# Folding the sums of squares of three norms from 128 to 64 rows, and stacking their high and low parts in one operand of the ones product

## The chip, the cores and the metric

One core of one Trainium2 chip. The metric is the device time of one execution in microseconds (us), the median of three. TensorE (PE) multiplies matrices, VectorE (DVE) and ScalarE (ACT) do element work, GpSimd (POOL) and SyncE (SP) issue transfers. TensorE's sums land in PSUM banks; the other tiles lie in SBUF, with 128 partitions (rows) each.

## The reference

Two layers of a hybrid token mixer over 512 tokens of width 1024, in float32, and a last norm. Three kinds of norm matter here:

```python
def rmsnorm(x, g):
    xf = x.astype(jnp.float32)
    y = xf * lax.rsqrt(jnp.mean(xf * xf, axis=-1, keepdims=True) + EPS)
    return (y * g.astype(jnp.float32)).astype(x.dtype)

# in hybrid_layer
h = rmsnorm(x, norm_g)                        # width 1024
... split_cols(h @ w_in)                      # cq (256 wide), ckv (128 wide), and others
q_c = rmsnorm(cq, cq_g) @ w_uq                # width 256
kv = rmsnorm(ckv, ckv_g) @ w_ukv              # width 128
```

Beside these stand windowed attention, gated linear attention and latent attention, their gates, and one output projection with a residual add in each layer.

## The kernel before, in words

**Layout.** Activations are kept turned: the features lie on the 128 partitions, the 512 tokens on the free axis. `xt` holds x as 8 such tiles. Every float32 operand of a product is split into a high part (`fp32r`, a rounded float32: ScalarE copies it) and a low part (VectorE subtracts the high part from the value), and a product is three matmuls: high by high, low by high, high by low.

**Pieces.** Each layer's weights are 77 pieces of 128 by 1024. SyncE loads a piece into a ring of 3 `raw` slots, ScalarE writes its high part `w_hi` (`split_hi`, L919), VectorE its low part `w_lo` (`split_lo`, L1240), each into one of 3 slots. TensorE multiplies a piece (`project`, L685) in four quarters, into one of three PSUM banks `ring` or into the four banks `nat`. A slot is written again when TensorE has finished the piece in it.

**The order of work** is a list written out by hand (`make_schedule`): quarters of pieces with named steps between them. Every engine walks the same list and does its own share of each name. `split_hi` stands at the last quarter of a piece (for the piece three on), `split_lo` at its second quarter (for the piece two on). TensorE, VectorE and ScalarE each work through their own queue in order; semaphores (`sum_hi`, `lat_sq_lo`, ...) tie the queues together.

**The three norms.** A norm needs, for each token, a sum over all features, that is over partitions. VectorE adds the squared tiles into `sq_sum` (128 by 512), and TensorE sums over the partitions with a product by a matrix of ones into the bank `aux`, every row of which then holds the sum. `sq_sum` is itself split, so this product is two matmuls: one with `lat_hi`, one with `lat_lo`.

- Width 1024: step `sum_split` (ScalarE L1071, VectorE L1333) splits the sum; step `rms` has the two matmuls L797 and L798. ScalarE then forms a rough rsqrt by Ln and Exp (L924, L926), and VectorE refines it (`refine`, L1223 to L1231). The second operation of `refine` (L1225) reads `aux` and sets it free.
- Width 256 (`latent`, 0) and 128 (`latent`, 1): the split is by ScalarE at the end of piece 7 (L1008, L1011, with the square L1009 between) and by VectorE in step `gla_gate` (L1401, twice). The two matmuls are L819 and L820. Step `latent_norm` refines. TensorE may begin (`latent`, 1) only when `aux` is free again.

Between these, the gated linear attention is set up: step `gla_gate` ends on ScalarE with the high part of the log decay (L1087), step `log_lo` is its low part on VectorE (L1408), step `gla_decay` multiplies both (L813, L814). Then VectorE rotates a query piece (L1604 to L1611), splits a piece, forms `k_dec` (L1377), takes over a query piece (L1634), splits a piece, and refines.

Of the kernel before, what the change touches and what calls it, by code (L numbers as in the profile page):

```python
# [17 lines left out]
F32 = mybir.dt.float32  # L18
F32R = mybir.dt.float32r
ALU = mybir.AluOpType  # L20
ACT = mybir.ActivationFunctionType
# [87 lines left out]
def make_schedule():  # L109
# [3 lines left out]
    def piece(*ps):  # L113
        for p in ps:
            for q in range(4):
                todo.append(("quarter", 4 * p + q))
# [8 lines left out]
    piece(PX)  # L125
    half(PC[0], 0)
# [19 lines left out]
    half(PQA[1], 1)  # L146
    half(PQB[0], 0)
# [160 lines left out]
def build_hybrid_trunk(nc, x_t, pieces, params, alpha, tables, consts, final_g, out, k_rope_dram, ends_dram):  # L308
    with ExitStack() as ctx:
# [67 lines left out]
        lat_rstd = merged[:, 6, :]  # L377
        state = merged[:, 0:4, :].rearrange("p a (c j v) -> p (a c) j v", c=2, j=2)
# [64 lines left out]
        warm_set = sig("warm_set", 0)  # L443
        sum_hi, sum_lo = sig("sum_hi", 1), sig("sum_lo", 1)
# [159 lines left out]
        def _(pe):  # L604
# [172 lines left out]
            for layer in range(DEPTH):  # L777
                u = 0
                for name, i in SCHEDULE:
# [11 lines left out]
                    if (name, i) == ("rms", 0):  # L791
# [5 lines left out]
                        pe.matmul(aux[:, :], ones_r[:, :], lat_hi[:, 1, :], start=True, stop=False)  # L797
                        mm = pe.matmul(aux[:, :], ones_r[:, :], lat_lo[:, 1, :], start=False, stop=True)  # L798
# [17 lines left out]
                    elif name == "latent":  # L816
                        aux_bank(layer, u)
                        pe.wait_ge(lat_sq_lo.sem, lat_sq_lo.at(layer, i + 1))
                        pe.matmul(aux[:, :], ones_r[:, :], lat_hi[:, 2 * i, :], start=True, stop=False)  # L819
                        mm = pe.matmul(aux[:, :], ones_r[:, :], lat_lo[:, 2 * i, :], start=False, stop=True)  # L820
# [91 lines left out]
        def _(act):  # L912
# [65 lines left out]
            for layer in range(DEPTH):  # L978
                u = 0
                for name, i in SCHEDULE:  # L980
# [5 lines left out]
                    elif name == "quarter" and i % 4 == 3:  # L986
# [18 lines left out]
                        if p == PC[2]:  # L1005
                            act.wait_ge(proj_free.sem, proj_free.at(layer, by_dve(first_output(p) + 1)))
                            act.wait_ge(lat_acc.sem, lat_acc.at(layer, 1))
                            nc.scalar.activation(lat_hi[:, 0, :], sq_sum, ACT.Copy).then_inc(lat_sq_hi.sem, 1)  # L1008
                            nc.scalar.activation(sq[0], latent[:, 2, :], ACT.Square).then_inc(lat_sq.sem, 1)  # L1009
                            act.wait_ge(lat_sq.sem, lat_sq.at(layer, 3))  # L1010
                            nc.scalar.activation(lat_hi[:, 2, :], sq[0], ACT.Copy).then_inc(lat_sq_hi.sem, 1)  # L1011
# [57 lines left out]
                    elif name == "sum_split":  # L1069
                        act.wait_ge(x_acc.sem, x_acc.at(layer, LATE))  # L1070
                        nc.scalar.activation(lat_hi[:, 1, :], sq_sum, ACT.Copy).then_inc(sum_hi.sem, 1)  # L1071
# [3 lines left out]
                    elif name == "gla_gate":  # L1075
# [11 lines left out]
                        nc.scalar.activation(log_hi, log_a, ACT.Copy).then_inc(log_hi_set.sem, 1)  # L1087
                    elif name == "gla_decay":
# [118 lines left out]
        def _(dve):  # L1207
# [110 lines left out]
            for layer in range(DEPTH):  # L1318
                u = 0
                for name, i in SCHEDULE:  # L1320
# [10 lines left out]
                    elif name == "sum_split":  # L1331
                        dve.wait_ge(sum_hi.sem, sum_hi.at(layer, 1))
                        nc.vector.tensor_tensor(lat_lo[:, 1, :], sq_sum, lat_hi[:, 1, :].bitcast(F32),  # L1333
                                                ALU.subtract).then_inc(sum_lo.sem, 1)
                    elif name == "rms":
# [61 lines left out]
                    elif name == "gla_gate":  # L1397

                        for n, squares in enumerate((sq_sum, sq[0])):
# [430 lines left out]
```

## Time and profile before

| | us |
|---|---|
| Median of 3 runs | 922.91 |
| Lowest and highest | 922.06 and 924.48 |
| The profiled execution's own time | 922.0 |
| Its span, from the first to the last instruction | 920.2 |
| TensorE busy | 913.2 (99%) |
| VectorE busy | 612.1 (67%) |
| ScalarE busy | 391.1 (43%) |

The mean granted clock of TensorE is 0.999. A matmul's length in the timeline is longer than its turn, since matmuls overlap: what one matmul costs a busy TensorE is the distance from its start to the next one's start. The same holds for operations of VectorE and ScalarE that follow each other without a wait, whose lengths overlap by about 0.1 us.

### The profile page before, as it was taken

How to read it: one execution, taken by the hardware profiler on the slowest of the kernel's cores; microseconds unless marked ns; L12 is line 12 of the kernel's file. 1: busy time of each engine (PE TensorE's matmuls, PEld its weight loads, DVE VectorE, ACT ScalarE, POOL GpSimd, SP SyncE). 2: the span in 40 equal slices, each digit the busy share in tenths (PEclk: the TensorE clock that was granted, in tenths of full speed). 3: DMA queues.
4: the chain of work that ended last, by engine and by line, in shares of the span. 5: the costliest groups of instructions: out<-in, count | busy, mean ns of one | idle time of the engine just before them, and what ended most of it. 6: DMA issues, size and time to landing. Idle time of an engine off the chain costs nothing.

```text
span 920.2 us, 13047 instructions
## 1 busy us (share of the span) xinstructions
PE 913.2 (99%) x5064; PEld 750.8 (82%) x5064; DVE 612.1 (67%) x1014; ACT 391.1 (43%) x724; POOL 31.9 (3%) x68
## 2 busy tenths in 40 slices
PE   9999999999999999999999999999999999999997
PEld 7988888888888777888889888888888887778886
DVE  7886468338656877575458855664567668876834
ACT  7463344225543455332444523442363435463324
POOL 0000000000000001000000000000000000100000
PEclk9999999999999999999999999999999999999999
DMA  8434325232534345422233433243245333454542
GB/s 295 132 98 127 115 70 160 94 110 80 153 114 133 93 132 161 138 91 92 92 115 96 124 92 115 71 160 108 76 115 163 100 115 115 131 148 135 152 123 91
DMA packets 47101, 111.02 MB, mean 121 GB/s; under 512 B 12784, under 2 KB 15744, under 8 KB 46912
## 3 DMA queue, kind: packets, MB, share of 16 engines
q1 hardware_dynamic: 40928, 100.66, 34.8%
q10 hardware_dynamic: 4064, 5.33, 2.2%
q0 software_dynamic: 2048, 4.20, 1.6%
q8 instruction: 40, 0.66, 0.3%
q14 instruction: 21, 0.17, 0.1%
HBM read 85.43 MB, written 2.24 MB: 95 GB/s over the span
## 4 chain that ended last, share of the span: by engine, by line
PE 97%; DVE 1%; DMA 1%; SPq 1%; ACT 0%; issue 0%; DVEq 0%
PE ring L685 75%; PE nat L685 9%; PE nat L879 3%; PE aux L902 2%; PE nat L858 1%; PE nat L700 1%; PE nat L699 1%; PE nat L701 1%; DMA raw<-pieces 1%; PE ring L700 1%; PE ring L699 1%; PE ring L701 1%; PE nat L763 1%; DVE merged L1218 1%; PE nat L842 0%; PE nat L830 0%
## 5 line engine op out<-in xcount | busy, mean ns | idle before, releaser
L685 PE MATMUL ring<-act_hi,w_hi 128*128 128x512 f32 x784 | 307.5, 392 | 0.0
L685 PE MATMUL ring<-act_lo,w_hi 128*128 128x512 f32 x784 | 305.4, 390 | 0.0
L685 PE MATMUL ring<-act_hi,w_lo 128*128 128x512 f32 x784 | 305.2, 389 | 0.0
L919 ACT ACTIVATE w_hi<-raw 128x1024 fp32r<-128x1024 f32 x152 | 161.7, 1064 | 331.8 <-PE ring L685 265.2
L1240 DVE TENSOR_TENSOR w_lo<-raw,w_hi 128x1024 fp32r<-128x1024 f32 x152 | 184.5, 1216 | 97.0 <-ACT w_hi L919 96.8
L685 PEld LDWEIGHTS ring<-act_hi,w_hi 128*128 128x128 f32 x784 | 147.2, 188 | 37.2 <-issue 7.3
L685 PEld LDWEIGHTS ring<-act_hi,w_lo 128*128 128x128 f32 x784 | 147.2, 188 | 31.0
L685 PEld LDWEIGHTS ring<-act_lo,w_hi 128*128 128x128 f32 x784 | 147.2, 188 | 29.8
L1595 DVE SCALAR_TENSOR_TENSOR gates<-ring,rstd 128x512 f32<-128x512 f32 x72 | 49.4, 686 | 78.8 <-PE ring L685 78.5
L685 PE MATMUL ring<-y_hi,w_hi 128*128 128x512 f32 x192 | 74.9, 390 | 0.0
L685 PE MATMUL ring<-y_hi,w_lo 128*128 128x512 f32 x192 | 74.7, 389 | 0.0
L685 PE MATMUL ring<-y_lo,w_hi 128*128 128x512 f32 x192 | 74.7, 389 | 0.0
L1067 ACT ACTIVATE gates<-gates 128x512 f32<-128x512 f32 x72 | 45.1, 626 | 17.8 <-DVE gates L1595 17.8
L685 PE MATMUL nat<-w_hi,act_hi 128*128 128x512 f32 (+1 forms) x128 | 48.0, 375 | 0.1
L685 PE MATMUL nat<-w_lo,act_hi 128*128 128x512 f32 (+1 forms) x128 | 47.8, 374 | 0.0
L685 PE MATMUL nat<-w_hi,act_lo 128*128 128x512 f32 (+1 forms) x128 | 47.8, 374 | 0.0
L1137 ACT ACTIVATE work<-nat,neg_top 128x256 f32<-128x256 f32 (+3 forms) x48 | 24.6, 530 | 42.4 <-DVE neg_top L1520 42.4
L685 PEld LDWEIGHTS ring<-y_hi,w_hi 128*128 128x128 f32 x192 | 36.0, 188 | 8.1 <-issue 0.7
L685 PEld LDWEIGHTS ring<-y_hi,w_lo 128*128 128x128 f32 x192 | 36.1, 188 | 7.6
L685 PEld LDWEIGHTS ring<-y_lo,w_hi 128*128 128x128 f32 x192 | 36.0, 188 | 7.3
L510 POOL DMA_DIRECT2D bank_g<-work x40 | 19.8, 502 | 612.9 <-DVE work L1459 354.1
L1649 DVE SCALAR_TENSOR_TENSOR gates<-gates,ring 128x512 f32<-128x512 f32 x32 | 22.0, 686 | 9.0 <-PE ring L685 8.9
(231 smaller groups left out, 1035.9 us busy)
## 6 DMA issues: line engine op xcount, KB each, us to landing
raw<-pieces SPq DMA_DIRECT2D x152, 512.0 KB, 3.5
bank_g<-work SPq DMA_DIRECT2D x80, 64.0 KB, 2.7
lat<-work SPq DMA_DIRECT2D x48, 64.0 KB, 2.7
bank_g<-work POOLq DMA_DIRECT2D x40, 64.0 KB, 2.5
bank_g<-work ACTq DMA_DIRECT2D x40, 64.0 KB, 3.3
xt<-x_t SPq DMA_DIRECT2D x8, 256.0 KB, 4.9
bank_a<-work SPq DMA_DIRECT2D x32, 64.0 KB, 2.0
bank_g<-bank_a SPq DMA_DIRECT2D x16, 128.0 KB, 4.0
```

Of the source, the lines that this page charges most:

```text
L510: engine.dma_start(dst[32 * j:32 * j + 32, S * i:S * i + S], work[32 * i:32 * i + 32, 3 + j, :]).then_inc(placed.sem, 16)
L685: mm = pe.matmul(dst, stationary, moving, start=start and i == 0, stop=stop and i == 2)
L699: pe.matmul(bank, act_hi[:, k, ts], w_hi[:, slot, cols], start=k == 0, stop=False)
L700: pe.matmul(bank, act_lo[:, k, ts], w_hi[:, slot, cols], start=False, stop=False)
L701: return pe.matmul(bank, act_hi[:, k, ts], w_lo[:, slot, cols], start=False, stop=k == KT - 1)
L879: mm = pe.matmul(nat[a][:, col:col + n], q, k, start=part == 0, stop=part == 2)
L919: nc.scalar.activation(w_hi[:, n % HL, :], raw[:, n % RAW, :], ACT.Copy).then_inc(hi_split.sem, 1)
L1067: nc.scalar.activation(gates[:, j if j >= 4 else 8 + j, :], gates[:, j, :], ACT.Tanh).then_inc(gate_tanh.sem, 1)
L1137: one = nc.scalar.activation(prob[a][:, keys], nat[a][:, keys], ACT.Exp, scale=C_SCALE, bias=neg_top[:, i % 2, 4 * n + a:4 * n + a + 1], a ...
L1240: nc.vector.tensor_tensor(w_lo[:, n % HL, :], raw[:, n % RAW, :], w_hi[:, n % HL, :].bitcast(F32), ALU.subtract).then_inc(lo_split.sem, 1)
L1595: nc.vector.scalar_tensor_tensor(gates[:, j, :], res, 0.5, rstd[:, :], ALU.mult, ALU.mult).then_inc(proj_free.sem, 1)
L1649: nc.vector.scalar_tensor_tensor(merged[:, j, :] if b == 0 else tile, tile, 1.0, z, ALU.add, ALU.mult).then_inc(proj_free.sem, 1)
```

## The change

All three sums of squares are folded before they are split. ScalarE copies the upper 64 rows of the sum to the lower 64 partitions of a spare tile (`merged`, 7, for the sums of widths 1024 and 256, `merged`, 1, for width 128), VectorE adds them to the lower 64 rows in place, ScalarE writes the high part of these 64 rows into rows 0 to 63 of `lat_hi`, and VectorE writes the low part into rows 64 to 127 of the same tile. One matmul by the ones then sums both parts. For width 1024 the two added operations are a new step `sum_fold` behind piece 0; for the other two, copies and adds take the places of the old splits, the high parts come at the end of ScalarE's share of `gla_gate`, and the low parts in a new step `latent_sums` behind piece 9.

```diff
@@ make_schedule
     piece(PX)
+    step(("sum_fold", 0))
     half(PC[0], 0)
     step(("sum_split", 0))
@@
     step(("log_lo", 0))
     half(PQA[1], 1)
+    step(("latent_sums", 0))
     half(PQB[0], 0)
     step(("gla_decay", 0), ("k_dec", 0))
@@ tiles
+        low, high = slice(0, 64), slice(64, 128)
+        sum_upper, lat_upper = merged[low, 7, :], (merged[low, 7, :], merged[low, 1, :])
@@ TensorE, rms
-                        pe.matmul(aux[:, :], ones_r[:, :], lat_hi[:, 1, :], start=True, stop=False)
-                        mm = pe.matmul(aux[:, :], ones_r[:, :], lat_lo[:, 1, :], start=False, stop=True)
+                        mm = pe.matmul(aux[:, :], ones_r[:, :], lat_hi[:, 1, :], start=True, stop=True)
@@ TensorE, latent
-                        pe.matmul(aux[:, :], ones_r[:, :], lat_hi[:, 2 * i, :], start=True, stop=False)
-                        mm = pe.matmul(aux[:, :], ones_r[:, :], lat_lo[:, 2 * i, :], start=False, stop=True)
+                        mm = pe.matmul(aux[:, :], ones_r[:, :], lat_hi[:, 2 * i, :], start=True, stop=True)
@@ ScalarE, last quarter of piece 7
-                            nc.scalar.activation(lat_hi[:, 0, :], sq_sum, ACT.Copy).then_inc(lat_sq_hi.sem, 1)
+                            act.wait_ge(sum_folded.sem, sum_folded.at(layer, 1))
+                            nc.scalar.activation(lat_upper[0], sq_sum[high, :], ACT.Copy).then_inc(lat_moved.sem, 1)
                             nc.scalar.activation(sq[0], latent[:, 2, :], ACT.Square).then_inc(lat_sq.sem, 1)
                             act.wait_ge(lat_sq.sem, lat_sq.at(layer, 3))
-                            nc.scalar.activation(lat_hi[:, 2, :], sq[0], ACT.Copy).then_inc(lat_sq_hi.sem, 1)
+                            nc.scalar.activation(lat_upper[1], sq[0][high, :], ACT.Copy).then_inc(lat_moved.sem, 1)
@@ ScalarE
                     elif name == "sum_split":
+                        act.wait_ge(sum_folded.sem, sum_folded.at(layer, 1))
+                        nc.scalar.activation(lat_hi[low, 1, :], sq_sum[low, :], ACT.Copy).then_inc(sum_hi.sem, 1)
+                    elif name == "sum_fold":
                         act.wait_ge(x_acc.sem, x_acc.at(layer, LATE))
-                        nc.scalar.activation(lat_hi[:, 1, :], sq_sum, ACT.Copy).then_inc(sum_hi.sem, 1)
+                        if layer > 0:
+                            act.wait_ge(merge_lo.sem, merge_lo.at(layer - 1, KT))
+                        else:
+                            act.wait_ge(proj_done.sem, proj_done.at(0, 0))
+                        nc.scalar.activation(sum_upper, sq_sum[high, :], ACT.Copy).then_inc(sum_moved.sem, 1)
@@ ScalarE, end of gla_gate
                         nc.scalar.activation(log_hi, log_a, ACT.Copy).then_inc(log_hi_set.sem, 1)
+                        for n, summed in enumerate((sq_sum, sq[0])):
+                            act.wait_ge(lat_folded.sem, lat_folded.at(layer, n + 1))
+                            nc.scalar.activation(lat_hi[low, 2 * n, :], summed[low, :], ACT.Copy).then_inc(lat_sq_hi.sem, 1)
@@ VectorE
                     elif name == "sum_split":
                         dve.wait_ge(sum_hi.sem, sum_hi.at(layer, 1))
-                        nc.vector.tensor_tensor(lat_lo[:, 1, :], sq_sum, lat_hi[:, 1, :].bitcast(F32),
+                        nc.vector.tensor_tensor(lat_hi[high, 1, :], sq_sum[low, :], lat_hi[low, 1, :].bitcast(F32),
                                                 ALU.subtract).then_inc(sum_lo.sem, 1)
+                    elif name == "sum_fold":
+                        dve.wait_ge(sum_moved.sem, sum_moved.at(layer, 1))
+                        nc.vector.tensor_tensor(sq_sum[low, :], sq_sum[low, :], sum_upper, ALU.add).then_inc(sum_folded.sem, 1)
@@ VectorE, gla_gate
-                        for n, squares in enumerate((sq_sum, sq[0])):
-                            dve.wait_ge(lat_sq_hi.sem, lat_sq_hi.at(layer, n + 1))
-                            nc.vector.tensor_tensor(lat_lo[:, 2 * n, :], squares, lat_hi[:, 2 * n, :].bitcast(F32),
-                                                    ALU.subtract).then_inc(lat_sq_lo.sem, 1)
+                        for n, summed in enumerate((sq_sum, sq[0])):
+                            dve.wait_ge(lat_moved.sem, lat_moved.at(layer, n + 1))
+                            nc.vector.tensor_tensor(summed[low, :], summed[low, :], lat_upper[n], ALU.add).then_inc(lat_folded.sem, 1)
@@ VectorE
+                    elif name == "latent_sums":
+                        for n, summed in enumerate((sq_sum, sq[0])):
+                            dve.wait_ge(lat_sq_hi.sem, lat_sq_hi.at(layer, n + 1))
+                            nc.vector.tensor_tensor(lat_hi[high, 2 * n, :], summed[low, :], lat_hi[low, 2 * n, :].bitcast(F32),
+                                                    ALU.subtract).then_inc(lat_sq_lo.sem, 1)
```

The rows of instructions that follow are given by engine, in the order of its queue, as line, operation, tiles and partitions by elements. The changed kernel has 15 more lines ahead of VectorE's part, so `split_lo` is L1240 before and L1255 in the change.

**VectorE, start of layer 0**, from the last square added (`merged<-merged`) to the low parts of pieces 3, 4 and 5 (`w_lo<-raw,w_hi`). Before:

```order
L1218 TENSOR_TENSOR merged<-merged 128x512 [waits x_acc,x_sq] x7
L1326 TENSOR_SCALAR neg_sink<-par_all 128x8
L1328 MEMSET y_hi 128x512
L1330 MEMSET bank_a 64x128
L1240 TENSOR_TENSOR w_lo<-raw,w_hi 128x1024 [waits hi_split]
L1333 TENSOR_TENSOR lat<-merged,lat 128x512 [waits sum_hi]
L1240 TENSOR_TENSOR w_lo<-raw,w_hi 128x1024 [waits hi_split] x2
```

and in the change:

```order
L1233 TENSOR_TENSOR merged<-merged 128x512 [waits x_acc,x_sq] x7
L1341 TENSOR_SCALAR neg_sink<-par_all 128x8
L1343 MEMSET y_hi 128x512
L1345 MEMSET bank_a 64x128
L1352 TENSOR_TENSOR merged<-merged 64x512 [waits sum_moved]
L1255 TENSOR_TENSOR w_lo<-raw,w_hi 128x1024 [waits hi_split]
L1348 TENSOR_TENSOR lat<-merged,lat 64x512 [waits sum_hi]
L1255 TENSOR_TENSOR w_lo<-raw,w_hi 128x1024 [waits hi_split] x2
```

The fold (L1352), which waits for ScalarE's copy, stands ahead of the low part of piece 3; the low part of the sum (L1348) stays behind it.

**ScalarE, latent stage**, around the high part of the log decay (`y_hi<-gates`), to the high parts of pieces 11 and 12 (`w_hi<-raw`). Before:

```order
L1082 ACTIVATE gates<-gates 128x1024 [waits gla_soft]
L1085 ACTIVATE later_r<-bank_a 128x128 [waits setup_loaded]
L1087 ACTIVATE y_hi<-gates 128x1024 [waits gate_log]
L919 ACTIVATE w_hi<-raw 128x1024 [waits proj_done,raw_loaded2]
L919 ACTIVATE w_hi<-raw 128x1024 [waits proj_done,raw_loaded0]
```

and in the change:

```order
L1097 ACTIVATE later_r<-bank_a 128x128 [waits setup_loaded]
L1099 ACTIVATE y_hi<-gates 128x1024 [waits gate_log]
L1102 ACTIVATE lat<-merged 64x512 [waits lat_folded] x2
L923 ACTIVATE w_hi<-raw 128x1024 [waits proj_done,raw_loaded2]
L923 ACTIVATE w_hi<-raw 128x1024 [waits proj_done,raw_loaded0]
```

Two copies (L1102) now stand between the high part of the log decay and the high part of piece 11.

**VectorE, latent stage**, from the low part of the log decay (`y_lo<-gates,y_hi`) to the second operation of `refine`. Before:

```order
L1408 TENSOR_TENSOR y_lo<-gates,y_hi 128x1024 [waits log_hi_set]
L1604 TENSOR_TENSOR work<-ring,gates 128x512 [waits proj_done]
...
L1611 TENSOR_TENSOR work<-work 128x512
L1240 TENSOR_TENSOR w_lo<-raw,w_hi 128x1024 [waits hi_split]
L1377 SCALAR_TENSOR_TENSOR bank_g<-nat,rstd_nat,gates 128x256 [waits v_a_set,dec_set]
...
L1634 SCALAR_TENSOR_TENSOR bank_g<-ring,rstd 128x512 [waits proj_done]
L1240 TENSOR_TENSOR w_lo<-raw,w_hi 128x1024 [waits hi_split]
L1223 TENSOR_TENSOR y_pre<-merged 128x512 [waits rough_set]
L1225 SCALAR_TENSOR_TENSOR y_pre<-aux,y_pre 128x512 [waits newton]
```

and in the change:

```order
L1430 TENSOR_TENSOR y_lo<-gates,y_hi 128x1024 [waits log_hi_set]
L1626 TENSOR_TENSOR work<-ring,gates 128x512 [waits proj_done]
...
L1633 TENSOR_TENSOR work<-work 128x512
L1426 TENSOR_TENSOR lat<-merged,lat 64x512 [waits lat_sq_hi] x2
L1255 TENSOR_TENSOR w_lo<-raw,w_hi 128x1024 [waits hi_split]
L1395 SCALAR_TENSOR_TENSOR bank_g<-nat,rstd_nat,gates 128x256 [waits v_a_set,dec_set]
...
L1656 SCALAR_TENSOR_TENSOR bank_g<-ring,rstd 128x512 [waits proj_done]
L1255 TENSOR_TENSOR w_lo<-raw,w_hi 128x1024 [waits hi_split]
L1238 TENSOR_TENSOR y_pre<-merged 128x512 [waits rough_set]
L1240 SCALAR_TENSOR_TENSOR y_pre<-aux,y_pre 128x512 [waits newton]
```

The two subtractions (L1426), before ahead of the log decay (L1401), now stand behind the query rotation (L1604 to L1611, in the change L1626 to L1633) and ahead of the low part of piece 12, of `k_dec` and of `refine`; two adds (L1419) have their old place.

## Rows read from the trace of the kernel before

**Rows 1.** The page: busy time and instructions of each engine; the last chain by engine.

```profile
PE 913.2 (99%) x5064; PEld 750.8 (82%) x5064; DVE 612.1 (67%) x1014; ACT 391.1 (43%) x724; POOL 31.9 (3%) x68
...
PE 97%; DVE 1%; DMA 1%; SPq 1%; ACT 0%; issue 0%; DVEq 0%
```

**Rows 2.** Timeline, TensorE, latent stage, layer 0: start, length (us), line, operands, [idle before <-releaser].

```profile
62.26 0.28 PE L813 MATMUL nat<-y_hi,later_r 128*128 128x256 f32 x1
...
65.97 0.39 PE L819 MATMUL aux<-lat,ones_r 128*128 128x512 f32 x1
...
66.43 0.40 PE L685 MATMUL ring<-act_hi,w_hi 128*128 128x512 f32 x1
...
71.89 0.39 PE L819 MATMUL aux<-lat,ones_r 128*128 128x512 f32 x1
...
72.35 0.40 PE L685 MATMUL nat<-w_hi,act_hi 128*128 128x512 f32 x1
```

**Rows 3.** Timeline, ScalarE, start of layer 0.

```profile
21.44 0.63 ACT L1071 ACTIVATE lat<-merged 128x512 fp32r<-128x512 f32 x1
```

**Rows 4.** Timeline, VectorE, start of layer 0.

```profile
22.08 1.15 DVE L1240 TENSOR_TENSOR w_lo<-raw,w_hi 128x1024 fp32r<-128x1024 f32 x1
```

**Rows 5.** Timeline, TensorE's matmuls, start of layer 0.

```profile
22.83 0.39 PE L685 MATMUL ring<-act_hi,w_lo 128*128 128x512 f32 x1
23.29 0.46 PE L685 MATMUL nat<-w_hi,act_hi 128*128 128x432 f32 x1
23.59 0.36 PE L685 MATMUL nat<-w_hi,act_lo 128*128 128x432 f32 x1
```

**Rows 6.** Timeline, TensorE's weight loads, start of layer 0.

```profile
23.28 0.19 PEld L685 LDWEIGHTS nat<-w_hi,act_hi 128*128 128x128 f32 x1 [0.49 <-DVE w_lo L1240]
```

**Rows 7.** Timeline, VectorE, start of layer 1.

```profile
467.15 2.29 DVE L1240 TENSOR_TENSOR w_lo<-raw,w_hi 128x1024 fp32r<-128x1024 f32 x2
```

**Rows 8.** Timeline, TensorE, start of layer 1.

```profile
477.01 0.35 PE L685 MATMUL nat<-w_hi,act_hi 128*128 128x432 f32 x1
```

**Rows 9.** Timeline, ScalarE, latent stage, layer 0.

```profile
47.47 1.28 ACT L1060 ACTIVATE y_hi<-merged 32x512 fp32r<-32x512 f32 x2 [2.44 <-DVE merged L1392]
...
49.75 0.62 ACT L1008 ACTIVATE lat<-merged 128x512 fp32r<-128x512 f32 x1
50.27 0.62 ACT L1009 ACTIVATE merged<-gates 128x512 f32<-128x512 f32 x1
...
56.33 1.06 ACT L1087 ACTIVATE y_hi<-gates 128x1024 fp32r<-128x1024 f32 x1 [1.36 <-DVE gates L1404]
57.29 1.04 ACT L919 ACTIVATE w_hi<-raw 128x1024 fp32r<-128x1024 f32 x1
```

**Rows 10.** Timeline, VectorE, latent stage, layer 0.

```profile
58.37 1.23 DVE L1240 TENSOR_TENSOR w_lo<-raw,w_hi 128x1024 fp32r<-128x1024 f32 x1 [2.08 <-ACT w_hi L919]
59.51 1.22 DVE L1408 TENSOR_TENSOR y_lo<-gates,y_hi 128x1024 fp32r<-128x1024 f32 x1
...
63.77 0.68 DVE L1611 TENSOR_TENSOR work<-work 128x512 f32<-128x512 f32 x1
64.37 1.22 DVE L1240 TENSOR_TENSOR w_lo<-raw,w_hi 128x1024 fp32r<-128x1024 f32 x1
...
67.67 1.22 DVE L1240 TENSOR_TENSOR w_lo<-raw,w_hi 128x1024 fp32r<-128x1024 f32 x1
69.58 0.69 DVE L1223 TENSOR_TENSOR y_pre<-merged 128x512 f32<-128x512 f32 x1 [0.69 <-ACT merged L926]
70.31 0.69 DVE L1225 SCALAR_TENSOR_TENSOR y_pre<-aux,y_pre 128x512 f32<-128x512 f32 x1
```

**Rows 11.** Timeline, VectorE, operations on halves of the partitions, layer 0.

```profile
31.77 0.68 DVE L1347 TENSOR_TENSOR work<-ring,gates 64x512 f32<-64x512 f32 x1
32.47 0.69 DVE L1348 TENSOR_TENSOR work<-ring,gates 64x512 f32<-64x512 f32 x1
33.08 0.69 DVE L1349 TENSOR_TENSOR work<-ring,gates 64x512 f32<-64x512 f32 x1
```

More of the change, by code:

```diff
@@ L443, in build_hybrid_trunk @@
         warm_set = sig("warm_set", 0)
+        sum_moved, sum_folded = sig("sum_moved", 1), sig("sum_folded", 1)
+        lat_moved, lat_folded = sig("lat_moved", 2), sig("lat_folded", 2)
         sum_hi, sum_lo = sig("sum_hi", 1), sig("sum_lo", 1)
```

## The prediction, made before the change was run

> **What bounds the kernel now.** I read the page first. TensorE is busy for 913.2 us and the chain that ended last is TensorE for 97% [rows 1]. So only two things move the time: the work on TensorE, and the moments at which it stands still. The timeline of TensorE in the first third of each layer shows matmuls without gaps, but for one place. In layer 0 the matmul at 22.83 is followed 0.46 us later by the first of piece 3 [rows 5], where the pace is about 0.23; its weight load starts at 23.28 and had waited for `w_lo` [rows 6], which VectorE finished at 22.08 + 1.15 = 23.23 [rows 4]. That gives the hand-over from VectorE to TensorE, 0.05 us, and the cost of starting again: the next matmul comes 0.30 us later [rows 5], where 432 columns at that pace need 0.23 x 432 / 512 = 0.19.
>
> **TensorE's work.** Three norms in two layers lose one matmul each, so 6 go, as the operand's 128 rows hold both parts. The two ones products of (`latent`, 0) take from 65.97 to 66.43, so 0.23 us each [rows 2]; the pair of `rms` has the same shape. **Term 1: 6 x 0.23 = 1.38 us less.** The Trainium skill (TensorE: Matmul & The Clock Gate, Back-to-back issue gap) gives about 131 ns for a sustained matmul of 512 columns. By it the term would be an estimated 0.8; the rows at hand say 0.23 each, and I go by them.
>
> **Prices of the added operations.** ScalarE's copy of 32 rows is half of a pair of 1.28 us, so as long as the 0.62 of 128 rows; copies that follow each other take 50.27 - 49.75 = 0.52 [rows 9]. VectorE's operation on 64 rows takes 0.68 to 0.69, like that on 128 [rows 10, 11]. Halving the rows saves them nothing. Two neighbours in one half of the partitions start 0.61 apart, two that change halves 0.70 [rows 11]: the overlap is lost. The Trainium skill (VectorE: DVE Perf Modes, Two Vector instructions with no wait between them) has this as a rule: an instruction whose input or output starts in another quadrant than the last one's begins only when all earlier ones have finished. Term 3 has two such places.
>
> **Start of layer 0.** ScalarE's copy of the upper half can start where the old split did, at 21.44, and ends at 22.07 [rows 3]; its waits for TensorE were met long before. VectorE adds from 22.11 (0.04 for the hand-over, as from 57.29 + 1.04 = 58.33 to 58.37 [rows 9, 10]) and, 0.61 later, may begin the low part of piece 3: 22.72 instead of 22.08 [rows 4]. TensorE already waits for exactly that tile. **Term 2: 0.64 us more**, once. Behind it ScalarE's high parts of the sum and of piece 4 come 1.5 us later or less, and the low part of piece 4 ends near 25.8; TensorE wants it 24 matmuls of 0.20 after 23.9, near 28.7, so nothing is added. In layer 1 the fold lies in the same place, but the low part of piece 3 ends at 469.44 [rows 7] and TensorE begins piece 3 at 477.01 [rows 8]: hidden with 7 us to spare.
>
> **Latent stage, both layers.** I move the times of layer 0; all of them hang on TensorE's end of piece 6, so they shift together with it. ScalarE's copies of upper halves take the place of the old high parts, and VectorE's adds that of the old low parts: nothing moves up to the log decay. Behind its high part ScalarE has two new copies, 2 x 0.52 = 1.04, and piece 11's high part goes from 57.29 to 58.33 [rows 9]. VectorE works without a pause from 58.37 to 67.67 + 1.14 = 68.81 (1.14 is the distance of 58.37 and 59.51) [rows 10], so it all shifts:
>
> - Low part of piece 11 at 59.41. Low part of the log decay at 60.55, done at 61.77. TensorE wants it at 62.26 [rows 2], its weight load one matmul earlier, near 62.03: met, with 0.2 to spare.
> - Last rotation at 63.77 + 1.04 = 64.81, done at 65.49. The first subtraction writes to the upper half, so it starts behind that end: 65.51 to 66.20. TensorE's product (`latent`, 0), due at 65.97 [rows 2], waits for it: weight load at 66.25, matmul at 66.26, the next at 66.56. That was 66.43 [rows 2]. The matmul saved there is gone and 0.13 more.
> - Second subtraction 66.12 to 66.81; piece 12's low part, back in the lower half, at 66.82 instead of 64.37 [rows 10]: all behind is 2.45 later. Piece 13's at 70.12, `refine` at 70.12 + 1.14 = 71.26. Before, `refine` stood idle until 69.58 for ScalarE [rows 10]; now VectorE itself is late. Its second operation comes 0.73 later (70.31 - 69.58) [rows 10], at 71.99, done at 72.68; it frees `aux`.
> - TensorE wants `aux` for (`latent`, 1) at 71.89 + 0.13 = 72.02 and gets it at 72.73. Its next matmul starts at 72.74 + 0.30 = 73.04, before it was 72.35 [rows 2]. **Term 3: 0.69 more in a layer, the two latent matmuls already taken off.**
>
> With the matmul of `rms` (0.23 less) a layer stands at +0.46, two at +0.92. What else is late costs nothing, since TensorE needs 24 x 0.227 = 5.4 us for a piece: the low part of piece 12 is done at 68.0 and `k_dec` before 70.2, both wanted at 73.0; piece 13's is done at 71.3 and wanted at 78.5. SyncE issues the loads of pieces 15 and 16 behind the low parts of 12 and 13, 2.45 us later than before, three pieces ahead of their use. Without this cover each would cost what it is late.
>
> **Sum.** 0.64 + 0.92 = 1.56 us more (term 1 is in it: 1.38 less against 2.94 of stalls). The profiled execution took 922.0, so 923.6 by it; it lies 0.9 under the median of 922.91. I forecast for the median: 922.9 + 1.6 = **924.5 us**. A difference under 0.3%, 2.8 us, is about what a measurement of this kernel can't tell from none.
>
> **Bounds.** The fold at the start: from 0 (if the low part of piece 3 could pass it, which an ordered queue excludes) to 0.69 + 0.04 = 0.73. ScalarE's two copies: 1.04 if they overlap as rows 9 show, 2 x 0.66 = 1.32 if each stands alone. The latent stalls move one for one with it, so a layer is between +0.26 (no overlap lost at the two changes of halves, 0.2 less) and +0.74.
>
> **Rivals.**
>
> - *All is hidden in the latent stage* (a chance of 0.13). If the stretch on VectorE has 1 us of room that I don't see, TensorE never waits for a sum or for `aux`: 922.9 + 0.64 - 1.38 = 922.2, and 921.5 if the start hides its fold too. For it: TensorE waits nowhere there now. Against it: there is no idle time on VectorE from 58.37 up to 68.8, and `refine` has only 71.89 - 0.23 - 71.00 = 0.66 us before TensorE wants `aux` [rows 2, 10].
> - *A third stall, and slower* (0.12). If the queue reaches the low part of the log decay more than 0.2 us later than I have it, TensorE stops at `gla_decay` too, and ScalarE's exponentials, which form the decays for `k_dec`, start late as well. Then `k_dec`, `refine` and `aux` are late by the same amount again. From 0.6 us more in a layer on (for instance two stand-alone copies, 0.28, and 0.1 more at each of three or four hand-overs) the sum is 1.56 + 1.2 = 2.8, and the kernel is over 0.3% slower: 925.7 to 927. For it: the margin is 0.2 us. Against it: the waits on this path are met well before, and such waits cost nothing in rows 9 and 10.
> - *The change removes nothing.* The order of the changed kernel has single ones products, so this is out; what stays possible is that TensorE's work falls and its time does not, which is my forecast.
>
> **How the numbers follow.** The forecast has 0.75. Its bounds are 922.9 + 0.64 + 2 x 0.26 = 924.1 and 922.9 + 0.73 + 1.48 = 925.1, and the runs shown lie 1.6 above and 0.9 below their median, of which a median keeps about half: 923.3 to 925.9. To leave out no more than 2 in 10, the range reaches to the hidden case (922.2, with half of its scatter) and half into the slower one: 921.7 to 926.2. Faster by over 0.3% (under 920.1) needs more than the whole of term 1: 0.02. Slower by over 0.3% (above 925.7) is most of the second rival: 0.11. Within: 0.87.
>
> **What would show it.** In the changed profile: 6 matmuls fewer. TensorE's first matmul of piece 3 in layer 0 near 23.9 with `w_lo` of VectorE as its releaser; none at 477. The low part of piece 12 directly behind two 64-row subtractions, and two waits of TensorE in each layer, one of 0.3 us for `lat` and one of 0.7 us for VectorE's second operation of `refine`. If these waits are missing the first rival holds; a wait at `gla_decay` is the second. A fall of more than 1.4 us would mean that something outside TensorE's own queue sets the end, and the reading of the page is wrong.

## The result, and the profile after

The changed kernel takes 923.95 us (median of 22 runs, 923.46 to 924.57) against 922.29 us for the kernel before (22 runs, 921.82 to 924.48), measured together. The ratio is 1.0018, with a 95% interval from 1.0012 to 1.0024: 1.7 us slower, in an interval from 1.1 to 2.2 us. The difference is real and small. The forecast was 1.6 us more, and no difference over 0.3%. In the table of experiments below, one execution of e1 (2376.5 us) and one of e2 (1015.6 us, at a lower granted clock of 0.85) lie far outside; the medians of 11 runs are hardly moved by them.

From the page of the changed kernel, the answers to [rows 1]:

```profile
PE 913.0 (99%) x5058; PEld 749.6 (81%) x5058; DVE 616.2 (67%) x1020; ACT 394.7 (43%) x730; POOL 31.8 (3%) x68
...
PE 90%; DVE 6%; ACT 1%; issue 1%; DMA 1%; SPq 1%; DVEq 0%; ACTq 0%
```

TensorE has 6 matmuls less, and is still busy or waiting from end to end. The chain that ended last now runs through VectorE for 6% of the span, where it was 1%. The view of waits names the places: who on TensorE waited for whom, total us, how often, the longest.

```profile
PE aux L778 <- DVE merged L1272: 1.2, 1, 1.2
PE nat L691 <- DVE w_lo L1255: 1.1, 1, 1.1
PE aux L824 <- DVE y_pre L1240: 0.9, 2, 0.5
PE aux L824 <- DVE lat L1426: 0.4, 2, 0.2
```

The first row is the warm-up, as before. The same view of the kernel before has only that row. The wait for `w_lo` was there already, but short (the next matmul came 0.46 us later instead of 0.23 [rows 5]); now it is 1.1 us. The two waits at L824 are new, and both come once in the latent stage of each layer. I take them in the order of time.

**Start of layer 0.** VectorE's timeline, to set beside [rows 4]:

```profile
20.35 1.49 DVE L1233 TENSOR_TENSOR merged<-merged 128x512 f32<-128x512 f32 x2
...
22.55 0.68 DVE L1352 TENSOR_TENSOR merged<-merged 64x512 f32<-64x512 f32 x1
23.16 1.21 DVE L1255 TENSOR_TENSOR w_lo<-raw,w_hi 128x1024 fp32r<-128x1024 f32 x1
```

and TensorE's, to set beside [rows 5]:

```profile
22.91 0.39 PE L691 MATMUL ring<-act_hi,w_lo 128*128 128x512 f32 x1
24.43 0.46 PE L691 MATMUL nat<-w_hi,act_hi 128*128 128x432 f32 x1 [1.13 <-DVE w_lo L1255]
24.73 0.35 PE L691 MATMUL nat<-w_hi,act_lo 128*128 128x432 f32 x1
```

The fold (L1352) stands between the last square and the low part of piece 3 (L1255), 0.61 us ahead of it. That tile is done at 23.16 + 1.21 = 24.37 (23.23 before), and TensorE's first matmul of piece 3 follows at 24.43. Before it was 23.29, so this is 1.14 us later and not 0.64. Of it, 0.43 us is not the fold: the last square is added at 20.35 + 1.49 = 21.84 here and at 21.41 in the execution before. From the end of that add to the start of the low part it is 1.32 us now and 0.67 before [rows 4], 0.65 more, and the low part itself takes 1.21 us instead of 1.15. So the fold costs 0.71 us in this timeline. The experiments below show that the time of the last square differs from one execution to the next.

**Start of layer 1.** VectorE again, the place of [rows 7]:

```profile
468.82 1.15 DVE L1255 TENSOR_TENSOR w_lo<-raw,w_hi 128x1024 fp32r<-128x1024 f32 x1
469.89 0.67 DVE L1352 TENSOR_TENSOR merged<-merged 64x512 f32<-64x512 f32 x1
470.49 1.21 DVE L1255 TENSOR_TENSOR w_lo<-raw,w_hi 128x1024 fp32r<-128x1024 f32 x1
```

The low part of piece 3 is done at 471.70, and the view of waits has no wait of TensorE there: hidden, as forecast.

**Latent stage.** The timelines of layer 0 are 0.88 us later than before (TensorE reaches the log decay's product at 63.14 instead of 62.26 [rows 2]); this much is to be taken off. ScalarE:

```profile
49.66 1.06 ACT L923 ACTIVATE w_hi<-raw 128x1024 fp32r<-128x1024 f32 x1
50.75 0.63 ACT L1013 ACTIVATE merged<-merged 64x512 f32<-64x512 f32 x1
51.41 0.63 ACT L1014 ACTIVATE merged<-gates 128x512 f32<-128x512 f32 x1
52.07 0.63 ACT L1016 ACTIVATE merged<-merged 64x512 f32<-64x512 f32 x1
...
57.20 1.06 ACT L1099 ACTIVATE y_hi<-gates 128x1024 fp32r<-128x1024 f32 x1 [1.21 <-DVE gates L1421]
58.17 1.13 ACT L1102 ACTIVATE lat<-merged 64x512 fp32r<-64x512 f32 x2
59.20 1.04 ACT L923 ACTIVATE w_hi<-raw 128x1024 fp32r<-128x1024 f32 x1
```

VectorE:

```profile
60.28 1.23 DVE L1255 TENSOR_TENSOR w_lo<-raw,w_hi 128x1024 fp32r<-128x1024 f32 x1 [3.12 <-ACT w_hi L923]
61.43 1.22 DVE L1430 TENSOR_TENSOR y_lo<-gates,y_hi 128x1024 fp32r<-128x1024 f32 x1
...
65.68 0.69 DVE L1633 TENSOR_TENSOR work<-work 128x512 f32<-128x512 f32 x1
66.40 1.29 DVE L1426 TENSOR_TENSOR lat<-merged,lat 64x512 fp32r<-64x512 f32 x2
67.72 1.23 DVE L1255 TENSOR_TENSOR w_lo<-raw,w_hi 128x1024 fp32r<-128x1024 f32 x1
...
71.03 1.22 DVE L1255 TENSOR_TENSOR w_lo<-raw,w_hi 128x1024 fp32r<-128x1024 f32 x1
72.16 0.69 DVE L1238 TENSOR_TENSOR y_pre<-merged 128x512 f32<-128x512 f32 x1
72.88 0.69 DVE L1240 SCALAR_TENSOR_TENSOR y_pre<-aux,y_pre 128x512 f32<-128x512 f32 x1
```

TensorE:

```profile
63.14 0.28 PE L818 MATMUL nat<-y_hi,later_r 128*128 128x256 f32 x1
...
67.23 0.47 PE L824 MATMUL aux<-lat,ones_r 128*128 128x512 f32 x1 [0.22 <-DVE lat L1426]
67.54 0.39 PE L691 MATMUL ring<-act_hi,w_hi 128*128 128x512 f32 x1
...
73.63 0.50 PE L824 MATMUL aux<-lat,ones_r 128*128 128x512 f32 x1 [0.44 <-DVE y_pre L1240]
73.97 0.40 PE L691 MATMUL nat<-w_hi,act_hi 128*128 128x512 f32 x1
```

and the weight load of the first latent product:

```profile
67.20 0.19 PEld L824 LDWEIGHTS aux<-lat,ones_r 128*128 128x128 f32 x1 [0.61 <-issue]
```

The high part of piece 11 starts 59.20 - 57.29 - 0.88 = 1.03 us late behind two new copies (L1102), and VectorE's queue with it: 60.28 - 58.37 - 0.88 = 1.03 [rows 10]. The two subtractions (L1426) put another 1.4 us ahead of piece 12's low part (67.72 - 64.37 - 0.88 = 2.47). `refine` begins at 72.16 with no idle time ahead of it, where it had 0.69 us before [rows 10]; its second operation ends at 73.57, and TensorE, which wanted `aux` 0.44 us earlier, starts at 73.63. Its next matmul comes at 73.97, where 72.35 + 0.88 = 73.23 would be as before: 0.74 us lost, the saved matmuls already in it.

### The profile page after: what moved, and what is told of

It is laid out like the page before. It is cut to its first block, busy times and chain, and to the rows that moved or that the text cites. A ratio compares the mean times of both kernels' runs of the same rounds, so it can differ in the third digit from the quotient of the medians.

```text
span 922.4 us, 13049 instructions
## 1 busy us (share of the span) xinstructions
PE 913.0 (99%) x5058; PEld 749.6 (81%) x5058; DVE 616.2 (67%) x1020; ACT 394.7 (43%) x730; POOL 31.8 (3%) x68
## 4 chain that ended last, share of the span: by engine, by line
PE 90%; DVE 6%; ACT 1%; issue 1%; DMA 1%; SPq 1%; DVEq 0%; ACTq 0%
PE ring L691 69%; PE nat L691 9%; PE nat L883 3%; PE aux L906 2%; DVE w_lo L1255 2%; PE nat L862 1%; PE nat L707 1%; PE nat L705 1%; PE nat L706 1%; DMA raw<-pieces 1%; PE ring L707 1%; PE ring L705 1%; PE ring L706 1%; PE nat L769 1%; ACT w_hi L923 1%
## 5 line engine op out<-in xcount | busy, mean ns | idle before, releaser
L1255 DVE TENSOR_TENSOR w_lo<-raw,w_hi 128x1024 fp32r<-128x1024 f32 x152 | 184.6, 1216 | 97.0 <-ACT w_hi L923 96.8
```

The lines of the kernel that those rows point to most:

```text
L1255: nc.vector.tensor_tensor(w_lo[:, n % HL, :], raw[:, n % RAW, :], w_hi[:, n % HL, :].bitcast(F32), ALU.subtract).then_inc(lo_split.sem, 1)
```

## The experiments

Each kernel was timed in 5 rounds against the kernel before on the same chip. The fourth column of numbers is the difference of the medians, and what my terms give for it. The last column is taken from the traces alone: the span less the start of TensorE's first matmul of piece 3, compared with the kernel before. For the kernel before this is 920.2 - 23.29 = 896.9 us [rows 5], and for the changed kernel 922.4 - 24.43 = 898.0 us, so +1.1. It leaves out what happens ahead of piece 3, the fold with it.

| Run | Median, us | Before, us | Ratio (95% interval) | Difference, us: measured, by the terms | From piece 3 on, us: start of piece 3, difference |
|---|---|---|---|---|---|
| e1_no_low_products | 920.71 | 922.30 | 0.9983 (0.9974 to 0.9992) | -1.6, -1.4 | 23.55, -1.5 |
| e2_only_rms | 922.55 | 922.30 | 1.0002 (0.9993 to 1.0012) | +0.25, +0.2 | 24.72, -0.5 |
| e3_only_latent | 923.68 | 922.30 | 1.0016 (1.0007 to 1.0025) | +1.4, +1.4 | 23.38, +1.4 |
| e4_copies_ahead | 921.88 | 922.30 | 0.9998 (0.9989 to 1.0007) | -0.4, -0.5 | 24.45, -1.1 |
| e5_latent_hidden | 921.71 | 922.22 | 0.9995 (0.9986 to 1.0003) | -0.5, -0.7 | 24.21, -1.4 |
| e6_start_hidden | 923.34 | 922.22 | 1.0012 (1.0004 to 1.0021) | +1.1, +0.9 | 23.63, +1.2 |
| e7_all_hidden | 920.93 | 922.22 | 0.9985 (0.9976 to 0.9994) | -1.3, -1.4 | 24.08, -1.4 |
| e8_copies_twice | 925.97 | 922.22 | 1.0051 (1.0039 to 1.0064) | +3.75, +3.6 | 23.82, +3.1 |
| e9_setup_behind | 920.25 | 922.18 | 0.9979 (0.9970 to 0.9988) | -1.9, -1.6 to -1.9 | 22.87, -1.4 |
| e10_sums_early | 921.59 | 922.18 | 0.9992 (0.9983 to 1.0002) | -0.6, -0.7 | 24.54, -1.5 |

An interval here is about 0.8 us to either side, as wide as most of the terms. (e8 has only 5 executions, from 925.68 to 928.54 us, and an interval of 1.1 us; the others have 11.) A single one of these kernels therefore settles little by its median. What carries the argument is that nine medians lie within 0.25 us of one sum, that e9 is at the edge of the range given for it, and that the waits which a kernel should have or lose are the ones in its trace.

The last column separates the two theories that follow better than the medians do. Theory A is that of the forecast: 0.64 us for the fold at the start, the rest in the latent stage. Theory B takes the 1.1 us by which piece 3 starts later in the changed kernel's profile as the price of the fold. From piece 3 on, the changed kernel loses 1.1 us, where A has 0.92 and B about 0.5. What is left of the difference of the medians is the start: 0.6 to 0.9 us in the six kernels that have the fold ahead of piece 3 (the change, e2, e4, e5, e8, e10), and -0.1 to 0.1 us in the four that have not and keep the set-up there (e1, e3, e6, e7). So the fold costs about 0.75 us, by this estimate.

**What a matmul is worth (e1).** The low parts' matmuls are left out of the kernel before, and with them the low parts of three sums:

```diff
-pe.matmul(aux[:, :], ones_r[:, :], lat_hi[:, 1, :], start=True, stop=False)
-mm = pe.matmul(aux[:, :], ones_r[:, :], lat_lo[:, 1, :], start=False, stop=True)
+mm = pe.matmul(aux[:, :], ones_r[:, :], lat_hi[:, 1, :], start=True, stop=True)
```

and the same for `lat_hi[:, 2 * i, :]`.

> This is the kernel before with only the matmuls of the low parts of the three ones products left out (6 in all; the sums lose their low parts, all operations of ScalarE and VectorE stay). Theory A (each such matmul is worth its pace of 0.23 us on a TensorE that never waits there): 1.38 us under the kernel before, about 920.9. Theory B (a matmul is worth less, since the weight load of the next one sets the pace): 0.8 us less or nothing.

1.6 us less. The interval excludes that they are worth nothing; 0.8 us is just inside it, but the trace has 1.5 us less from piece 3 on, and the pace of 0.23 in [rows 2] gives 1.4. The whole gain that the change could have is this.

**One half of the change alone (e2, e3).** e2 keeps the fold for width 1024 and has the latent norms as before; e3 is the reverse. Extracts:

```diff
 e2, against the change
-nc.scalar.activation(lat_upper[0], sq_sum[high, :], ACT.Copy).then_inc(lat_moved.sem, 1)
+nc.scalar.activation(lat_hi[:, 0, :], sq_sum, ACT.Copy).then_inc(lat_sq_hi.sem, 1)
...
 e3, against the change
-    step(("sum_fold", 0))
...
-                        mm = pe.matmul(aux[:, :], ones_r[:, :], lat_hi[:, 1, :], start=True, stop=True)
+                        pe.matmul(aux[:, :], ones_r[:, :], lat_hi[:, 1, :], start=True, stop=False)
+                        mm = pe.matmul(aux[:, :], ones_r[:, :], lat_lo[:, 1, :], start=False, stop=True)
```

> The change for the norm of width 1024 alone; the two latent norms as before. Theory A (the fold at the start of layer 0 holds the low part of piece 3 back by 0.64 us, two matmuls saved): +0.64 - 0.46 = +0.2 us over the kernel before. Theory B (the start costs the 1.1 us by which TensorE's piece 3 starts later in the changed kernel's profile, the latent stage the small rest): +1.1 - 0.46 = +0.65 us.

> The change for the two latent norms alone; width 1024 as before, so nothing is folded at the start. Theory A (0.69 us more in each layer): +1.4 us over the kernel before. Theory B (start 1.1, the rest in the latent stage): about +1.0 us.

+0.25 and +1.4 us. Theory B, that the start costs 1.1 us, takes +0.65 and +1.0; the medians lie with theory A in both, by 0.4 us, which the intervals alone would not decide. The traces do: e3 loses 1.4 us from piece 3 on, where B has 1.0. The two halves add up to 1.63 us, the whole was 1.66. The latent stage is where the time went.

**Which of the added operations delays `aux` (e4, e10, e5).** e4 moves ScalarE's copies ahead of the high part of the log decay, where it stood idle for 1.36 us [rows 9]:

```diff
+                        for n, summed in enumerate((sq_sum, sq[0])):
+                            act.wait_ge(lat_folded.sem, lat_folded.at(layer, n + 1))
+                            nc.scalar.activation(lat_hi[low, 2 * n, :], summed[low, :], ACT.Copy).then_inc(lat_sq_hi.sem, 1)
                         act.wait_ge(gate_log.sem, gate_log.at(layer, 1))
                         nc.scalar.activation(log_hi, log_a, ACT.Copy).then_inc(log_hi_set.sem, 1)
```

e10 moves VectorE's subtractions instead, and e5 does both:

```diff
-    step(("rope_k", 0), ("gla_gate", 0))
+    step(("rope_k", 0), ("gla_gate", 0), ("latent_sums", 0))
...
-    step(("latent_sums", 0))
```

> The changed kernel with ScalarE's two latent high parts ahead of the high part of the log decay, where ScalarE stands idle, instead of behind it. Theory A (VectorE's queue is then 1.03 us earlier: no wait at the first latent product, and at the second one aux comes at 72.59 instead of 73.62, next matmul 0.33 us under the kernel before instead of 0.69 over it): 0.64 + 2 x (-0.33 - 0.23) = -0.5 us against the kernel before, 2.1 under the change. Rival C (TensorE's waits come from the two subtractions in front of k_dec and refine alone, not from ScalarE's copies): 0 to 0.3 us under the change.

> The changed kernel with only VectorE's latent low parts moved, directly behind its log decay; ScalarE's copies stay behind the high part of the log decay. Theory A (the subtractions lie in the time in which VectorE waits for the high part of piece 11 anyway, so VectorE's queue is 1.04 us late instead of 2.45; refine then frees aux 0.1 us before TensorE's weight load wants it): no wait of TensorE in the latent stage, 0.64 - 1.38 = -0.74 us against the kernel before, 2.4 under the change, like the version with both moved. Rival F (ScalarE's copies by themselves are enough to delay aux): a wait of 0.3 us or more in each layer, -0.1 us or more against the kernel before.

> The changed kernel with ScalarE's two latent high parts ahead of the high part of the log decay, and VectorE's two latent low parts directly behind its log decay, where it stands idle for 2 us. Theory A (no wait is left in the latent stage): 0.64 - 6 x 0.23 = -0.74 us against the kernel before. If aux or k_dec were late for another reason, a wait would stay and the time would be near that of the copies alone moved, -0.5 us or more.

-0.4, -0.6 and -0.5 us against the kernel before, so 2.1 to 2.3 us under the change. Rival C (the subtractions alone) would have left e4 within 0.3 us of the change's time, and falls. Rival F (the copies alone) would have left e10 at -0.1 us or more. The interval of e10 reaches from -1.6 to +0.2 us and doesn't exclude that; its view of waits has no wait in the latent stage, and its time from piece 3 on is that of e5, so F falls too. One move is enough, or nearly: `aux` is in time once VectorE's queue is no more than about 1.35 us late (the 0.69 us of idle time ahead of `refine` and the 0.66 us behind it). e10 is 1.04 us late and e4 1.4, and in e4 a rest is there, 0.17 us in a layer:

```profile
72.34 0.39 PE L691 MATMUL ring<-act_hi,w_lo 128*128 128x512 f32 x1
72.63 0.50 PE L824 MATMUL aux<-lat,ones_r 128*128 128x512 f32 x1
72.97 0.39 PE L691 MATMUL nat<-w_hi,act_hi 128*128 128x512 f32 x1
```

The starts are 0.29 and 0.34 us apart instead of 0.23. VectorE in e10, with the subtractions in what was its idle time, and in e5:

```profile
58.94 1.29 DVE L1425 TENSOR_TENSOR lat<-merged,lat 64x512 fp32r<-64x512 f32 x2 [1.65 <-ACT lat L1101]
60.41 1.23 DVE L1254 TENSOR_TENSOR w_lo<-raw,w_hi 128x1024 fp32r<-128x1024 f32 x1 [0.18 <-ACT w_hi L922]
...
69.71 1.22 DVE L1254 TENSOR_TENSOR w_lo<-raw,w_hi 128x1024 fp32r<-128x1024 f32 x1
70.84 0.69 DVE L1237 TENSOR_TENSOR y_pre<-merged 128x512 f32<-128x512 f32 x1
```

```profile
56.99 1.29 DVE L1425 TENSOR_TENSOR lat<-merged,lat 64x512 fp32r<-64x512 f32 x2
59.03 1.23 DVE L1254 TENSOR_TENSOR w_lo<-raw,w_hi 128x1024 fp32r<-128x1024 f32 x1 [0.76 <-ACT w_hi L922]
...
68.34 1.22 DVE L1254 TENSOR_TENSOR w_lo<-raw,w_hi 128x1024 fp32r<-128x1024 f32 x1
70.23 0.69 DVE L1237 TENSOR_TENSOR y_pre<-merged 128x512 f32<-128x512 f32 x1 [0.68 <-ACT merged L929]
```

In e10 the subtractions wait for ScalarE's copies, and piece 11's low part follows 1.47 us behind their start, since it has to wait for its high part anyway. In e5 `refine` again has 0.68 us of idle time ahead of it, as before the change.

**The start (e6, e7).** The fold stands behind the low part of piece 3, the split behind the second half of piece 1:

```diff
     piece(PX)
-    step(("sum_fold", 0))
     half(PC[0], 0)
-    step(("sum_split", 0))
+    step(("sum_fold", 0))
     half(PC[0], 1)
+    step(("sum_split", 0))
     piece(PC[1])
```

e7 has this and both moves of e5.

> The changed kernel with the fold of the first sum behind the low part of piece 3, and the split behind the second half of piece 1 (both steps half a piece later). Theory A: the 0.64 us at the start go, +0.92 us is left against the kernel before. Theory B (the start cost 1.1 us): +0.5 us is left. Rival: the sum is ready too late for its ones product, and the wait moves there: no gain against the change.

> The changed kernel with both rearrangements: fold behind the low part of piece 3, latent high parts ahead of the high part of the log decay, latent low parts behind the log decay. Theory A (all that is added lies beside TensorE's work): 6 matmuls less and nothing more, -1.38 us against the kernel before, about 920.9. It would then be the fastest of the three versions. Otherwise a wait of TensorE is left and shows in its timeline.

e6 is 0.5 us under the change, and e7 0.8 under e5, which differs from it by this move alone. Theory A has 0.64 for both, theory B 1.1. With everything that was added out of TensorE's way, e7 is 1.3 us under the kernel before (1.4 by its trace from piece 3 on) and 3.0 us under the change: that is the size of the 6 matmuls. Still it has a wait of 0.8 us at piece 3, beside the warm-up and one for the first high parts of x:

```profile
PE aux L777 <- DVE merged L1271: 1.2, 1, 1.2
PE nat L690 <- DVE w_lo L1254: 0.8, 1, 0.8
PE ring L745 <- ACT act_hi L956: 0.5, 1, 0.5
```

**Is the chain right, or only the sum (e8).** Each of the two copies of ScalarE is preceded by another of the same size:

```diff
                             act.wait_ge(lat_folded.sem, lat_folded.at(layer, n + 1))
+                            nc.scalar.activation(lat_upper[n], summed[low, :], ACT.Copy)
                             nc.scalar.activation(lat_hi[low, 2 * n, :], summed[low, :], ACT.Copy).then_inc(lat_sq_hi.sem, 1)
```

> The changed kernel with each of ScalarE's two latent copies preceded by another copy of the same size to a spare tile, so that high part and low part of piece 11 come 2 x 0.52 = 1.04 us later. Theory A (what TensorE waits for is the end of one chain on VectorE, so the delay counts once in a layer, although the low part of the log decay is then late for its product too): +2.1 us over the change, +3.6 over the kernel before. Rival D (a third stall at the log decay's product comes on top): 2 x (1.04 + 0.8) = +3.7 over the change.

2.1 us over the change by the medians, 2.0 by the traces from piece 3 on: 1.04 in a layer, counted once. The waits of TensorE in e8:

```profile
PE aux L778 <- DVE merged L1273: 1.2, 1, 1.2
PE nat L818 <- DVE y_lo L1431: 1.1, 2, 0.5
PE aux L824 <- DVE lat L1427: 1.0, 2, 0.5
PE aux L824 <- DVE y_pre L1241: 0.9, 2, 0.5
PE nat L691 <- DVE w_lo L1256: 0.5, 1, 0.5
```

The margin at the log decay's product is used up and a third wait appears (L818, 0.5 us in each layer), but the wait for `aux` does not grow with it. TensorE arrives later at `aux` by what it lost earlier, and the end is set by VectorE's queue alone. So rival D, with 3.7 us, falls. This also bears on the slower rival of the prediction. Its price, 0.6 us more in a layer for a queue 0.6 us later, counts the delay once, as e8 does; its words that `aux` would be "late by the same amount again" don't hold. Nor did the decays come late: in e8 `k_dec` starts at 69.31, directly behind piece 12's low part.

**What is left at the start (e9).** e7, with the three small set-up operations of VectorE (L1326 to L1330 in the kernel before) behind the fold:

```diff
-                        nc.vector.tensor_scalar(neg_sink[:, :], par_all[:, layer, SINKS:SINKS + A_HEADS], -1.0, None,
-                                                ALU.mult).then_inc(sink_neg.sem, 1)
-                        nc.vector.memset(ab1.bitcast(F32), 1.0).then_inc(ones_row.sem, 1)
-                        nc.vector.memset(v_as[0:64, 0, :], 0.0).then_inc(v_cleared.sem, 1)
```

The same three lines stand behind the fold's `tensor_tensor` instead.

> The version with both rearrangements, and VectorE's three small set-up operations of a layer (the negated sinks and two memsets, 0.6 to 0.7 us before the low part of piece 3) now behind the fold of the sum. Theory E (in layer 0 the low part of piece 3 always stands at the end of VectorE's queue behind the last square, and TensorE waits for it, in every execution, by 0.2 to 0.9 us): that tile is ready about 0.6 us earlier, the wait at the start shrinks by 0.2 to 0.6, and the time falls to 920.4 to 920.7, 1.6 to 1.9 us under the kernel before. Rival: ScalarE's high part of piece 3 or the data from HBM comes no earlier, the wait stays, 920.9.

920.25 us, 0.7 us under e7 and 1.9 us under the kernel before, the fastest version. VectorE begins piece 3's low part directly behind the last square:

```profile
20.04 1.49 DVE L1232 TENSOR_TENSOR merged<-merged 128x512 f32<-128x512 f32 x2
21.59 1.23 DVE L1254 TENSOR_TENSOR w_lo<-raw,w_hi 128x1024 fp32r<-128x1024 f32 x1
22.73 0.68 DVE L1346 TENSOR_TENSOR merged<-merged 64x512 f32<-64x512 f32 x1
```

TensorE starts piece 3 at 22.87 in its profile, 0.29 us behind the matmul ahead of it, so the wait is all but gone. From piece 3 on e9 takes what e7 takes; its gain lies at the start. This part of the gain should have nothing to do with the folding, and the kernel before could have had it too; no run shows that.

## Why the prediction was right, and where it was off

- **Term 1, the matmuls.** 1.38 us forecast. e1 has 1.6 and e7 1.3, and from piece 3 on the traces of e1, e5, e7, e9 and e10 all have 1.4 to 1.5, so the size holds. The Trainium skill's 131 ns (TensorE: Matmul & The Clock Gate, Back-to-back issue gap) would have made it an estimated 0.8; the rows of this kernel have 0.23 us, and the measurement decides for them.
- **Term 2, the fold at the start.** 0.64 us forecast. In VectorE's timeline the low part of piece 3 starts 0.65 us later behind the last square and takes 0.06 longer, 0.71 in all; the two pairs with and without the fold have 0.5 and 0.8 us, the whole set about 0.75. What I missed is what it stands on. I took TensorE's wait for piece 3 as the 0.23 us of one profile. In the profiles of the kernels with nothing but the set-up between the last square and that low part, TensorE starts piece 3 between 23.29 and 24.08 (the kernel before, e3, e1, e6, e7), and the time of the last square differs by as much. So the forecast of 23.9 for the changed kernel's profile was off by 0.5 us, though the difference was not.
- **Term 3, the latent stage.** 0.69 us in a layer forecast; 0.74 in the profile of layer 0, 0.7 from e3. The queue came out to 0.02 us: with 0.88 added, the subtraction was forecast for 66.39 and started at 66.40, piece 12's low part 67.70 and 67.72, the second operation of `refine` 72.87 and 72.88. The two waits are those forecast. The hand-over was mis-sized at the first: the first subtraction ended at 66.40 + 0.68 = 67.08, as forecast, but the weight load started at 67.20 and the matmul at 67.23, so 0.12 and 0.15 us behind it and not 0.05 and 0.06. Therefore the wait, forecast to leave 0.13 us, left 67.54 - 66.43 - 0.88 = 0.23. It cost nothing more in the end, since the second wait, behind VectorE's queue, takes it in. There the hand-over is 0.06 as forecast (73.57 to 73.63), and the cost of starting again 0.34 us, not 0.30: this is the 0.05 between 0.69 and 0.74.
- **The overlap lost between halves.** The subtraction starts 0.72 us behind the operation ahead of it, and piece 12's low part 0.71 behind the second subtraction, where neighbours in the same half have 0.61. The trace agrees with the rule of the Trainium skill (VectorE: DVE Perf Modes, Two Vector instructions with no wait between them) that an instruction whose output starts in another quadrant, a group of 32 partitions, is held until the earlier ones have finished.
- **ScalarE's copies in the place of the old splits.** I wrote that nothing moves there. They took longer than what they replaced (below), but ScalarE's idle time ahead of the high part of the log decay covered it: that stands at 57.20, where it was 56.33 [rows 9] and 0.88 is the shift.
- **The rivals.** The hidden case did not come: e4, e5 and e10 show that it takes a move of the operations. The slower rival did not come either: TensorE has no wait at the log decay's product (no L818 in the view of waits). Its step "late by the same amount again" is wrong, as e8 shows; the delay of the queue counts once, as in the price that I gave it.
- **The sum.** +1.56 forecast, +1.66 measured. Against the median shown with the profile, 922.91, I said 924.5; the median of 22 runs of the kernel before is 922.29. On that base the forecast is 923.85, and 923.95 was measured. In the working of the range one step is wrong: half of the 0.9 us below the median is 0.45, so the inner band starts at 923.65 and not at 923.3. The range itself doesn't rest on it.

## What to carry to other kernels

Where one engine is busy from end to end, a saving on it is worth its pace, and an operation added on another engine is free only if it fits an idle stretch of that engine ahead of the next thing that the bound engine wants. Look for that stretch in the timeline before choosing the place: with the added operations where the change has them the kernel is 1.7 us slower, with the same operations moved by a step or two it is 1.3 us faster. Halving the partitions of an operation saves nothing here (0.68 us on 64 rows as on 128 [rows 10, 11]); stacking two half operands in one product does, 0.23 us each time. When a tile is late already, everything ahead of it in its engine's queue is on the path, the small set-up operations too.

## What the runs showed of the hardware that was not expected

ScalarE too seems to lose its overlap when an operation goes from one part of the partitions to another. In the changed kernel the copy of rows 64 to 127 to rows 0 to 63 (L1013) starts 1.09 us behind `w_hi`, and the square behind it another 0.66 us later (49.66, 50.75, 51.41). In the kernel before, the copy on all rows in the same places starts 0.97 behind, and the square 0.52 behind it (48.78, 49.75, 50.27 [rows 9]):

```profile
48.78 1.06 ACT L919 ACTIVATE w_hi<-raw 128x1024 fp32r<-128x1024 f32 x1
```

The copies within the lower half (L1102) keep their 0.52: the pair takes 1.13 us. The pair of [rows 9] at 47.47, which writes to rows 32 to 63 and then to rows 64 to 95, takes 1.28 us at the same length of each. One place goes the other way: the operation behind L1016 (L1090) starts 0.54 us behind it, though L1016 read the upper half, and before 0.65 behind L1011, which did not. No run was made for it, so the cause is not shown.

The start of an execution scatters by more than the folding costs there. In the twelve profiles of these kernels VectorE ended its last square between 21.24 us (e8) and 22.19 us (e7), with the same operations ahead of it. TensorE's first matmul of piece 3 comes 0.05 to 0.06 us behind the end of `w_lo` whenever it waits for it, and from there on kernels with the same work take the same time (e1, e5, e7, e9 and e10 are within 0.1 us of each other, with starts of piece 3 between 22.87 and 24.54). So this scatter goes to the end one for one. Its cause is open. Of the 0.8 us between the kernel before and e7, ScalarE's queue has nearly all by its first copy of a whole piece, at 13.17 and 13.96; its wait for data just ahead of that copy is 0.54 us in both.
